# Expert blocks that add their rows into two HBM accumulators in turn, instead of one

## The chip, the core and the metric

The kernel runs on one core of a Trainium2 chip. The metric is the device time of one execution, in microseconds (us). A core has TensorE (PE in the profile; its weight loads are PEld), VectorE (DVE), ScalarE (ACT), GpSimd (POOL) and SyncE (SP), each with its own instruction stream, tied together by semaphores. Data moves between HBM and the on-chip memory (SBUF, 128 partitions) by DMAs, which SP and GpSimd issue; "SPq" and "POOLq" are their queues.

## What is computed

One layer of a decoder block on 1024 tokens of width 1024, in f32. The last part is a mixture of experts: each token goes to 8 of 64 experts of width 256, and the weighted results are added to a shared expert's.

```python
# x (1, 1024, 1024); adaLN, then three parallel mixers, one output projection
y = concat([diff_attention(...), rwkv7_time_mix(...), chunk_gmlp(...)]) @ w_out
x = x + g1 * rmsnorm(y, norm_post_mix)
h = rmsnorm(x, norm_pre_ffn) * (1 + sc2) + sh2
# mixture of experts: sigmoid scores, top 8 of 64 within 4 of 8 groups
for every block of rows of one expert e (tok: token numbers, w: their weights):
    hb = silu(h[tok] @ w1[e]) * (h[tok] @ w3[e])
    routed[tok] += (hb @ w2[e]) * w
shared = (silu(h @ ws1) * (h @ ws3)) @ ws2
x = x + g2 * rmsnorm(routed + shared, norm_post_ffn)
```

## The kernel before, in words

The program runs stages one after another, with a barrier between them: projection (`project`), attention (`attend`), the RWKV mixer (`rwkv`), and `norm_route_experts`, which does the output projection, the routing and the shared expert for 8 tiles of 128 tokens and then goes straight into `experts`.

**Attention.** It works through 32 items (4 heads x 8 query blocks). VectorE takes the row maxima, ScalarE the exponentials, TensorE the products; VectorE writes item i's result into `o[i % 2]` (L736, after waiting for the store of item i-2), and SP stores it to `ymix` (L646). Ahead of these stores SP issues the small constants of the next stage and the eight loads `p_mixed<-mixed` (L643). All of SP's DMAs go down one hardware queue (q1 in the profile).

**The accumulator.** `acc` is an HBM tensor of 1024 rows (and 128 spare ones). `norm_route_experts` stores the shared expert's rows there, so it needs no zeroing.

**The expert loop.** The tokens of each expert are cut into blocks of up to 128 rows. The number of blocks depends on the data; the last round of four may hold blocks beyond it, called phantom blocks here, whose indices are out of range and whose rows are skipped. Per block b:
- GpSimd gathers the token rows of block b+4 (`gathered<-h,idx`, L2377), and adds block b's 128 result rows into `acc` by an indirect DMA that adds (`acc<-y_rows,scatter_idx`, L2393). Before the latter it waits for `y_ready` (the rows are in SBUF) and for `y_out`, the landing of scatter b-1, since two scatter-adds to the same rows must not be in flight together.
- ScalarE splits expert weights into a high f32r part (L2411, L2419), computes the silu (L2423) and copies the result out of PSUM into `y_rows` (L2446, L2447), of which there are two; `y_free` tells it that scatter b-2 has landed.
- VectorE computes the low parts (L2470, L2479) and the gated activation (L2491).
- TensorE runs the products (L2546 up, L2568 and L2572 down) and the transposes.
- SP loads experts' weights, 3 MB each, into four slots (L2585, L2592; it tells ScalarE of their landing at L2345 and L2339).

**The tail.** When all scatters have landed, SP loads `acc` in 8 tiles (L2363). Per tile ScalarE squares and sums (L2453) and forms 1/rms; VectorE multiplies by the post-norm gain (L2519) and adds the scaled row to the residual (L2528); SP stores the result (L2366).

## Time and profile before

| | us |
|---|---|
| three runs | 1922.32, 1926.11, 1934.88 |
| median | 1926.11 |
| span of the profiled execution, first to last instruction | 1924.1 |
| TensorE / VectorE / ScalarE / GpSimd busy in it | 1746.1 / 1410.6 / 1137.8 / 465.8 |
| expert loop, first to last silu | 940.5 to 1892.2 |
| tail, from the acc loads on | 1896.35 to 1924.1 |

For the profiled execution the profile gives the span, not a separate device time; the median of the runs lies 2.0 us above that span. Busy time of an engine is a sum over the span and says nothing by itself of what the end waits for; a wait of an engine costs time only if somebody later waits for that engine. A row of waits names the engine and line that sat idle, and behind the arrow what ended the idle time. A row of a stretch gives its bounds and length, the busy time of PE, PEld, DVE, ACT and POOL with their instructions, PE's granted clock as a share of 2.4 GHz, the DMA engines' busy share, and GB/s. A group of instructions reads: its name and count, | busy time, mean ns | idle time before them and what ended most of it. "issue" means that nothing in the profile accounts for it.

### The profile page before, as it was taken

What the parts mean: (1) busy time and instruction counts of PE and PEld (TensorE: products, weight loads), DVE (VectorE), ACT (ScalarE), POOL (GpSimd) and SP (SyncE); (2) the same over time, 40 slices, a digit from 0 to 9 for tenths busy, and PEclk for the clock granted to TensorE, in tenths of its full rate; (3) what the DMA queues carried; (4) which work ended last, traced back from release to release, by engine and by line L of the source; (5) the groups of instructions that cost most, each with busy time, mean ns of one, the idle gap of its engine ahead of it and who ended that gap; (6) DMA issues with size and microseconds to landing.
All of it is one profiled execution on the core that took longest, in us unless ns stands there. A gap on an engine that the chain in (4) does not pass through costs nothing. (4 is left out here: it accounts for less than half of the span.)

```text
span 1924.1 us, 38146 instructions
## 1 busy us (share of the span) xinstructions
PE 1746.1 (91%) x10357; PEld 1353.5 (70%) x10358; DVE 1410.6 (73%) x2642; ACT 1137.8 (59%) x2188; POOL 465.8 (24%) x361
## 2 busy tenths in 40 slices
PE   3998999777599978998699999999999999999994
PEld 2787887555378756776577777777777677777773
DVE  6587651588478756666488888888888788888887
ACT  4411221477466543343477777777777677777776
POOL 0011100000022201336233333332333223333231
PEclk8999999999699978999799999999999999999997
DMA  9267610300200162428789978899888999899975
GB/s 358 82 197 208 199 53 28 130 16 17 93 6 8 33 232 77 111 79 173 243 266 294 298 220 277 252 311 332 266 260 292 315 302 284 259 285 300 316 233 194
DMA packets 132525, 380.04 MB, mean 198 GB/s; under 512 B 27365, under 2 KB 39998, under 8 KB 130380
## 3 DMA queue, kind: packets, MB, share of 16 engines
q1 hardware_dynamic: 97276, 288.36, 43.0%
q0 software_dynamic: 35168, 90.60, 19.5%
q8 instruction: 50, 0.82, 0.2%
q14 instruction: 31, 0.25, 0.0%
HBM read 333.82 MB, written 82.13 MB: 216 GB/s over the span
## 5 line engine op out<-in xcount | busy, mean ns | idle before, releaser
L2470 DVE TENSOR_TENSOR w_low<-w_experts,w_high 128x1024 fp32r<-128x1024 f32 x388 | 457.1, 1219 | 91.6 <-issue 63.4
L2411 ACT CAST w_high<-w_experts 128x1024 fp32r x390 | 390.0, 1049 | 94.8 <-issue 80.4
L2393 POOL DMA_INDIRECT acc<-y_rows,scatter_idx x96 | 185.0, 1927 | 604.8 <-DMA acc<-y_rows,scatter_idx 363.6
L2546 PE MATMUL rbank<-w_high,xT_high 128*128 128x512 f32 x776 | 314.7, 406 | 8.5 <-DVE xT_low L2485 8.5
L2546 PE MATMUL rbank<-w_high,xT_low 128*128 128x512 f32 x776 | 308.4, 397 | 0.0
L2546 PE MATMUL rbank<-w_low,xT_high 128*128 128x512 f32 x776 | 305.6, 394 | 0.0
L2568 PE MATMUL rbank<-w_experts,upper 128*128 x384 | 180.8, 593 | 1.9 <-DVE actT_low L2476 1.9
L2546 PEld LDWEIGHTS rbank<-w_high,xT_high 128*128 128x128 f32 x776 | 147.6, 190 | 40.2 <-DVE xT_low L2485 8.1
L2546 PEld LDWEIGHTS rbank<-w_high,xT_low 128*128 128x128 f32 x776 | 146.8, 189 | 33.4
L2546 PEld LDWEIGHTS rbank<-w_low,xT_high 128*128 128x128 f32 x776 | 147.4, 190 | 31.0
L2377 POOL DMA_INDIRECT gathered<-h,idx x96 | 137.5, 1432 | 44.5 <-issue 27.1
L2419 ACT CAST w_high<-w_experts 128x512 fp32r x192 | 110.3, 626 | 25.2 <-issue 22.5
L2479 DVE TENSOR_TENSOR w_low<-w_experts,w_high 128x512 fp32r<-128x512 f32 x192 | 123.2, 682 | 0.2
L2572 PE MATMUL rbank<-w_high,actT_high 128*128 128x512 f32 x192 | 113.9, 593 | 0.0
L2538 PEld LDWEIGHTS rbank<-ident,gathered 128*128 128x128 f32 x784 | 103.3, 192 | 11.1 <-DMA gathered<-h,idx 2.9
L1722 POOL DMA_INDIRECT lists<-ids,list_dest x64 | 70.0, 1094 | 165.3 <-DVE list_dest L1982 148.2
L525 PE MATMUL pbank<-w_in_high,hT_high 128*128 128x512 f32 x256 | 104.7, 409 | 2.2 <-DVE w_in_low L354 1.9
L2538 PE MATMUL rbank<-ident,gathered 128*128 128x128 f32 x784 | 104.0, 276 | 2.6 <-DMA gathered<-h,idx 2.6
L525 PE MATMUL pbank<-w_in_low,hT_high 128*128 128x512 f32 x256 | 102.3, 399 | 0.0
L525 PE MATMUL pbank<-w_in_high,hT_low 128*128 128x512 f32 x256 | 102.0, 398 | 0.0
L2568 PEld LDWEIGHTS rbank<-w_experts,upper 128*128 128x128 f32 x384 | 65.7, 191 | 48.0 <-issue 48.0
L932 POOL TENSOR_TENSOR r_k<-p_mixed,k 128x256 f32<-128x256 f32 x8 | 6.0, 747 | 341.3 <-DVE operands L1190 341.3
(445 smaller groups left out, 3611.7 us busy)
## 6 DMA issues: line engine op xcount, KB each, us to landing
w_experts<-in_exp_w SPq DMA_DIRECT2D x384, 512.0 KB
qT<-in_w_ada POOLq DMA_DIRECT2D x16, 1024.0 KB, 6.0
w_raw<-in_w_in SPq DMA_DIRECT2D x24, 512.0 KB, 6.8
w_ada<-in_w_ada SPq DMA_DIRECT2D x16, 512.0 KB, 15.1
p_mixed<-mixed SPq DMA_DIRECT2D x8, 512.0 KB, 8.4
w_out<-in_w_out SPq DMA_DIRECT2D x1, 4096.0 KB, 12.5
x_kept<-x SPq DMA_DIRECT2D x8, 512.0 KB
acc_tile<-acc SPq DMA_DIRECT2D x8, 512.0 KB, 7.1
```

Of the source, the lines that this page charges most:

```text
L525: q = mm(bank[u % RING][:], lhs, rhs, start=(k == 0 and i == 0), stop=(k == KC - 1 and i == 2))
L1722: pool.indirect_dma_start(flat, bass.IndirectOffsetOnAxis(ap=w.dest[:, n:n + 1], axis=0), ids[:, t:t + 1], None).then_inc(lists_out[t % 2] ...
L2377: pool.indirect_dma_start(xg[j][:], None, dr["h2"], bass.IndirectOffsetOnAxis(ap=idx[j][:], axis=0), bounds_check=S - 1, oob_is_err=False) ...
L2393: pool.indirect_dma_start(dr["acc"], bass.IndirectOffsetOnAxis(ap=sidx[j][:], axis=0), y[j % 2][:], None, bounds_check=S - 1, oob_is_err=F ...
L2411: act.copy(w13_s[par][0][:, which, k], w13[:, bass.ds(w, 1), which, k].squeeze(1)).then_inc(w_high, 1)
L2419: act.copy(w2_s[half][0], w2[:, bass.ds(w, 1), 1, half * BANK:(half + 1) * BANK].squeeze(1)).then_inc(d_high, 1)
L2470: dve.tensor_tensor(w13_s[par][1][:, which, k], w13[:, bass.ds(w, 1), which, k].squeeze(1), w13_s[par][0][:, which, k], ALU.subtract).then ...
L2479: dve.tensor_tensor(w2_s[half][1], w2[:, bass.ds(w, 1), 1, half * BANK:(half + 1) * BANK].squeeze(1), w2_s[half][0], ALU.subtract).then_in ...
L2538: q = pe.transpose(ps_x[k // 4][:, (k % 4) * P:(k % 4 + 1) * P], xg[j][:, 0:D].rearrange("p (c k) -> p k c", k=KC)[:, k, :], ident[:])
L2546: q = pe.matmul(ps_h[:].rearrange("p (a n) -> p a n", a=2), xT[a][:, k, :], w13_s[par][z][:, :, k, :], start=(k == 0 and m == 0), stop=(k ...
L2568: pe.matmul(ps_y[n][:], aT[:], w2[:, bass.ds(w, 1), 0, n * BANK:(n + 1) * BANK].squeeze(1), start=True, stop=False)
L2572: q = pe.matmul(ps_y[n][:], aT_s[a][:], w2_s[n][z], start=False, stop=(m == 2))
```

## The change

There are now two accumulators in HBM. Even blocks add to `acc`, which starts as the shared expert's rows; odd blocks add to a new `acc1`, which starts at zero. VectorE clears a tile of 128x1024 at the start of attention, and SP writes it eight times over `acc1`, behind the `p_mixed` loads. In the expert loop a scatter no longer waits for the one before it, only for the one before that, which goes to the same accumulator; GpSimd counts `y_free` up before it waits for `y_ready`. In the tail SP first loads `acc1`, once the odd scatters have landed, then waits for the even ones and for the last users of the memory that is reused (the last weight splits of ScalarE and VectorE, TensorE's last product), and loads `acc`. VectorE adds the two tiles, waits for the sum, and goes on as before.

```diff
--- before.py
+++ after.py
@@ -611,6 +611,7 @@
         o = [sb(f"o{b}", [P, P]) for b in range(2)]
         junk = sb("squares", [P, P])
         st = [sb(f"soft_stats{b}", [P, 12]) for b in range(4)]
+        zero = sb("zero_rows", [P, D])
         ps_long = ctx.enter_context(nc.psum_tensor("ps_long", [P, 2, S], F32))
         ps_short = ctx.enter_context(nc.psum_tensor("ps_short", [P, 2, S // 2], F32))
         ps_s = (ps_long, ps_short)
@@ -620,6 +621,7 @@
         s_mm, s_max, s_exp, a_ready, t_mm, t_read, o_mm, o_rstd, o_ready = (sem(n) for n in (
             "scores_mm", "scores_max", "scores_exp", "attn_ready", "attnT_mm", "attnT_copied", "o_mm", "o_rstd", "o_ready"))
         o_out, mixed_in = [sem(f"o_out{b}") for b in range(2)], sem("mixed_in")
+        zero_done, zero_out = sem("att_zero_done"), sem("att_zero_out")
         mixed = keep["mixed"]
         assert nc.sbuf_base <= MIXED_AT
 
@@ -641,12 +643,16 @@
             rwkv_constants(nc, io, dr, keep, sp)
             for c in range(NT):
                 sp.dma_start(mixed[c][:], dr["mixed"][c * P:(c + 1) * P, :]).then_inc(mixed_in, 16)
+            sp.wait_ge(zero_done, 1)
+            for t in range(NT):
+                sp.dma_start(dr["acc1"][t * P:(t + 1) * P, :], zero[:]).then_inc(zero_out, 16)
             for i, (h, n) in enumerate(ITEMS):
                 sp.wait_ge(o_ready, i + 1)
                 sp.dma_start(dr["ymix"][n * P:(n + 1) * P, h * P:(h + 1) * P], o[i % 2][:]).then_inc(o_out[i % 2], 16)
             for b in range(2):
                 sp.wait_ge(o_out[b], 16 * (N // 2))
             sp.wait_ge(mixed_in, 16 * NT)
+            sp.wait_ge(zero_out, 16 * NT)
 
         @block.scalar
         def _(act):
@@ -695,6 +701,7 @@
         def _(dve):
             step = Steps(dve, dve_step)
             tt, ts, stt = dve.tensor_tensor, dve.tensor_scalar, dve.scalar_tensor_tensor
+            dve.memset(zero[:], 0.0).then_inc(zero_done, 1)
             dve.memset(keep["rwkv"]["wa2"][64:128, BW:], 0.0)
             dve.memset(keep["rwkv"]["wa2"][0:64, 0:BW], 0.0)
 
@@ -2309,16 +2316,21 @@
     w_high, w_low, x_low = sem("w_high"), sem("w_low"), sem("x_low")
     aT_high, d_high, d_low = sem("aT_high"), sem("w2_high"), sem("w2_low")
     xg_in, idx_ready = keep["xg_in"], keep["idx_ready"]
-    x_mm, x_copied, xw_ready, up_mm, silu_done, act_ready, at_mm, aT_ready, dn_mm, y_ready, y_out, y_free = (
+    x_mm, x_copied, xw_ready, up_mm, silu_done, act_ready, at_mm, aT_ready, dn_mm, y_ready, y_free = (
         sem(n) for n in ("x_mm", "x_copied", "xw_ready", "up_mm", "silu_done", "act_ready",
-                         "at_mm", "aT_ready", "dn_mm", "y_ready", "e_y_out", "e_y_free"))
+                         "at_mm", "aT_ready", "dn_mm", "y_ready", "e_y_free"))
+    y_out, sums_of = [sem(f"e_y_out{j}") for j in range(2)], [dr["acc"], dr["acc1"]]
     TURNS = (BLOCKS + 3) // 4
+    slots_at = keep["parts_at"]
     post, x2 = keep["post2"], [keep["x2"][t // 4][:, t % 4, :] for t in range(NT)]
     acc_tile = [nc.alloc_sbuf_tensor_at(f"acc_tile{t}", [P, D], F32, offset=keep["acc_at"][t]) for t in range(NT)]
     acc_post = [nc.alloc_sbuf_tensor_at(f"acc_post{t}", [P, D], F32, offset=W_OUT_AT + t * D * 4) for t in range(NT)]
     squares = [nc.alloc_sbuf_tensor_at(f"acc_squares{n}", [P, D], F32, offset=half1 + n * D * 4) for n in range(2)]
+    acc1_at = [slots_at + n * D * 4 for n in (18, 19, 20, 21, 22, 23)] + [half1 + n * D * 4 for n in (2, 3)]
+    acc1_tile = [nc.alloc_sbuf_tensor_at(f"acc1_tile{t}", [P, D], F32, offset=acc1_at[t]) for t in range(NT)]
     f_st = nc.alloc_sbuf_tensor_at("f_stats", [P, NT, 3], F32, offset=keep["acc_at"][NT])
-    f_step, acc_in = sem("f_act_step"), [sem(f"acc_in{t}") for t in range(NT)]
+    f_step, acc_in, acc1_in = sem("f_act_step"), [sem(f"acc_in{t}") for t in range(NT)], [sem(f"acc1_in{t}") for t in range(NT)]
+    f_added, f_held = sem("f_added"), sem("f_held")
     f_rstd, posted, sums, outs = sem("f_rstd"), sem("f_posted"), sem("f_sums"), sem("f_out")
     def n_blocks(eng):
         return eng.value_load(tab[0:1, 2, E - 1:E], min_val=E, max_val=BLOCKS)
@@ -2358,9 +2370,19 @@
                 sp.dma_start(keep["x2"][half][:, t % 4, :], dr["x2"][t * P:(t + 1) * P, :]).then_inc(keep["x2_in"][half], 16)
         sp.wait_ge(dn_mm, sp.value_load(tab[0:1, 2, E - SLOTS + 1:E - SLOTS + 2], min_val=1, max_val=BLOCKS) + 1)
         sp.dma_start(keep["post2"][:], dr["rows"][:, 5 * D:6 * D].partition_broadcast(P)).then_inc(keep["post_in"], 16)
-        sp.wait_ge(y_out, n_blocks(sp) * 16)
+        nb = n_blocks(sp)
+        sp.wait_ge(y_out[1], nb // 2 * 16)
         for t in range(NT):
-            sp.dma_start(acc_tile[t][:], dr["acc"][t * P:(t + 1) * P, :]).then_inc(acc_in[t], 16)
+            sp.dma_start(acc_tile[t][:], dr["acc1"][t * P:(t + 1) * P, :]).then_inc(acc_in[t], 16)
+        sp.wait_ge(y_out[0], (nb + 1) // 2 * 16)
+        sp.sem_inc(f_held, 1)
+        sp.wait_ge(w_high, (nb + 3) // 4 * 16 + 10)
+        sp.sem_inc(f_held, 1)
+        sp.wait_ge(w_low, (nb + 3) // 4 * 16 + 8)
+        sp.sem_inc(f_held, 1)
+        sp.wait_ge(dn_mm, (nb + 3) // 4 * 4 + 1)
+        for t in range(NT):
+            sp.dma_start(acc1_tile[t][:], dr["acc"][t * P:(t + 1) * P, :]).then_inc(acc1_in[t], 16)
         for t in range(NT):
             sp.wait_ge(sums, t + 1)
             sp.dma_start(out[0][t * P:(t + 1) * P, :], x2[t]).then_inc(outs, 16)
@@ -2369,7 +2391,7 @@
     def gpsimd(pool):
         pool.wait_ge(tab_done, 1)
         nb = n_blocks(pool)
-        pool.sem_inc(y_free, 3)
+        pool.sem_inc(y_free, 2)
 
         def gather(n, j):
             pool.wait_ge(idx_ready, n + 1)
@@ -2386,13 +2408,14 @@
                     pool.wait_ge(x_mm, b + 1)
                     pool.wait_ge(xw_ready, b + 1)
                     gather(b + 4, j)
+                    pool.wait_ge(y_out[j % 2], (i * 2 + j // 2) * 16)
+                    pool.sem_inc(y_free, 1)
                     pool.wait_ge(y_ready, b + 2)
                     pool.sem_inc(held, 1)
-                    pool.wait_ge(y_out, b * 16)
-                    pool.sem_inc(y_free, 1)
-                    pool.indirect_dma_start(dr["acc"], bass.IndirectOffsetOnAxis(ap=sidx[j][:], axis=0), y[j % 2][:], None,
-                                            bounds_check=S - 1, oob_is_err=False, compute_op=ALU.add).then_inc(y_out, 16)
-        pool.wait_ge(y_out, (nb + 3) // 4 * 64)
+                    pool.indirect_dma_start(sums_of[j % 2], bass.IndirectOffsetOnAxis(ap=sidx[j][:], axis=0), y[j % 2][:], None,
+                                            bounds_check=S - 1, oob_is_err=False, compute_op=ALU.add).then_inc(y_out[j % 2], 16)
+        for j in range(2):
+            pool.wait_ge(y_out[j], (nb + 3) // 4 * 32)
 
     def scalar(act):
         act.wait_ge(tab_done, 1)
@@ -2449,7 +2472,7 @@
         f_after = Steps(act, f_step)
         act.wait_ge(w_low, (nb + 3) // 4 * 16 + 8)
         for t in range(NT):
-            act.wait_ge(acc_in[t], 16)
+            act.wait_ge(f_added, t + 1)
             f_after.then(act.activation(squares[t % 2][:], acc_tile[t][:], ACT.Square, accum_out=f_st[:, t, 0:1]))
             f_after.then(act.activation(f_st[:, t, 1:2], f_st[:, t, 0:1], ACT.Ln, scale=1.0 / D, bias=keep["eps"][:, 0:1]))
             act.activation(f_st[:, t, 2:3], f_st[:, t, 1:2], ACT.Exp, scale=-0.5).then_inc(f_rstd, 1)
@@ -2516,6 +2539,9 @@
 
         def times_post(t):
             dve.wait_ge(acc_in[t], 16)
+            dve.wait_ge(acc1_in[t], 16)
+            dve.tensor_tensor(acc_tile[t][:], acc_tile[t][:], acc1_tile[t][:], ALU.add).then_inc(f_added, 1)
+            dve.wait_ge(f_added, t + 1)
             dve.tensor_tensor(acc_post[t][:], acc_tile[t][:], post[:], ALU.mult).then_inc(posted, 1)
 
         times_post(0)
@@ -2702,6 +2728,7 @@
         "h2": nc.dram_tensor("h2", (S + P, D + E), F32).ap(),
         "lists": nc.dram_tensor("lists", (E * LISTS + 1, P), F32).ap(),
         "acc": nc.dram_tensor("acc", (S + P, D), F32).ap(),
+        "acc1": nc.dram_tensor("acc1", (S + P, D), F32).ap(),
         "ymix": nc.dram_tensor("ymix", (S, D), F32).ap(),
     }
     build(nc, io, out, dr)
```

What stands in each engine's stream, before and after. First SP in attention: `p_mixed` is loaded, `ymix<-o` are the 32 stores of attention's results. Before:

```order
L643 DMA p_mixed_2660<-mixed 128x1024
L643 DMA p_mixed_2661<-mixed 128x1024
L643 DMA p_mixed_2662<-mixed 128x1024
L646 DMA ymix<-o 128x128 [waits o_ready] x32
L596 UNCONDITIONAL_BRANCH [waits mixed_in,o_out1,o_out0]
L895 UNCONDITIONAL_BRANCH [waits barrier_Pool_Activation_PE_DVE_SP_release]
L904 DMA w_out<-in_w_out 128x8x1024 [waits rwkv_in]
```

and after:

```order
L645 DMA p_mixed_2661<-mixed 128x1024
L645 DMA p_mixed_2662<-mixed 128x1024
L648 DMA acc<-zero_rows 128x1024 [waits att_zero_done]
L648 DMA acc<-zero_rows 128x1024 x7
L651 DMA ymix<-o 128x128 [waits o_ready] x32
L596 UNCONDITIONAL_BRANCH [waits mixed_in,att_zero_out,o_out1,o_out0]
L902 UNCONDITIONAL_BRANCH [waits barrier_Pool_Activation_PE_DVE_SP_release]
L911 DMA w_out<-in_w_out 128x8x1024 [waits rwkv_in]
```

The eight writes of zeros stand between the last `p_mixed` load and the first store, and the stage's end waits for them too.

Then GpSimd in the expert loop, two of the four blocks of a round. The semaphores carry reused names here: `var_in` and `v_rstd` before are `y_ready` and `y_out`; after, `var_in` and `v_rstd` are the two `y_out` (even and odd), and `arg_ready` is `y_ready`. Before:

```order
L2377 DMA gathered_4435<-h,idx 128x1088 [waits idx_ready]
L2389 REGISTER_ALU
L2391 REGISTER_ALU [waits var_in]
L2393 DMA acc<-y_rows_7994,scatter_idx_8002 1152x1024 [waits v_rstd]
L2375 REGISTER_ALU [waits lam_exp,att_act_step]
L2377 DMA gathered_4436<-h,idx 128x1088 [waits idx_ready]
L2389 REGISTER_ALU
L2391 REGISTER_ALU [waits var_in]
L2393 DMA acc<-y_rows_7995,scatter_idx_8003 1152x1024 [waits v_rstd]
```

and after:

```order
L2399 DMA gathered_4446<-h,idx 128x1088 [waits idx_ready]
L2411 ISA
L2413 REGISTER_ALU [waits var_in]
L2415 DMA acc<-y_rows_8007,scatter_idx_8015 1152x1024 [waits arg_ready]
L2397 REGISTER_ALU [waits lam_exp,att_act_step]
L2399 DMA gathered_4447<-h,idx 128x1088 [waits idx_ready]
L2413 REGISTER_ALU [waits v_rstd]
L2415 DMA acc<-y_rows_8008,scatter_idx_8016 1152x1024 [waits arg_ready]
```

The scatter itself now waits for the block's rows alone, the landing of an older scatter is waited for ahead of that, at L2413, and that older scatter is the one of two blocks ago.

Last VectorE in the tail, where the waits again carry reused names. Before:

```order
L2519 TENSOR_TENSOR acc_post_8014<-acc_tile_8006,post_7971 128x1024 [waits yc_ready,pb_own_out2,var_in]
L2519 TENSOR_TENSOR acc_post_8015<-acc_tile_8007,post_7971 128x1024 [waits yc_out]
L2528 SCALAR_TENSOR_TENSOR x_kept_7972<-acc_post_8014,f_stats,x_kept_7972 128x1024 [waits bias_mm,bias_rows_ready,pb_own_out1]
L2519 TENSOR_TENSOR acc_post_8016<-acc_tile_8008,post_7971 128x1024 [waits act_step]
L2528 SCALAR_TENSOR_TENSOR x_kept_7972<-acc_post_8015,f_stats,x_kept_7972 128x1024 [waits bias_mm,bias_rows_ready,pb_own_out1]
```

and after:

```order
L2543 TENSOR_TENSOR acc_tile_8019<-acc_tile_8019,acc_tile_8037 128x1024 [waits sv_mm,table_done,pb_own_out0,arg_ready]
L2545 TENSOR_TENSOR acc_post_8027<-acc_tile_8019,post_7984 128x1024 [waits X_ready]
L2543 TENSOR_TENSOR acc_tile_8020<-acc_tile_8020,acc_tile_8038 128x1024 [waits bias_mm,yc_ready]
L2545 TENSOR_TENSOR acc_post_8028<-acc_tile_8020,post_7984 128x1024 [waits X_ready]
L2554 SCALAR_TENSOR_TENSOR x_kept_7985<-acc_post_8027,f_stats,x_kept_7985 128x1024 [waits A_mm,masked,pb_read]
L2543 TENSOR_TENSOR acc_tile_8021<-acc_tile_8021,acc_tile_8039 128x1024 [waits bias_rows_ready,yc_out]
```

A sum of two tiles (L2543) stands ahead of each product (L2545), and the product waits for it (`X_ready` is `f_added`).

## Rows read from the trace of the kernel before

**Rows 1.** The page, costliest groups: the expert loop's scatter-adds.
```profile
L2393 POOL DMA_INDIRECT acc<-y_rows,scatter_idx x96 | 185.0, 1927 | 604.8 <-DMA acc<-y_rows,scatter_idx 363.6
```

**Rows 2.** Busy time by engine over the expert loop, core 0.
```profile
945.00:1897.00 952.00, 943.16 (x4219) 723.77 (x4217) 786.73 (x1341) 732.38 (x1147) 320.49 (x191) 1.00 0.87 276
```

**Rows 3.** Who waited for whom, 1000 to 1850 us: total, times, longest.
```profile
POOL acc L2393 <- DMA acc<-y_rows,scatter_idx: 345.9, 56, 9.0
...
ACT w_high L2411 <- SPq L2345: 14.4, 5, 6.7
...
ACT y_rows L2446 <- POOLq L2392: 1.2, 1, 1.2
```

**Rows 4.** The silu, once a block: all of them, then four in the timeline.
```profile
L2423 ACT ACTIVATE act<-rbank x97: 365/385/400, 940.5 to 1892.2; 128x256 f32<-128x256 f32 x97
...
1000.79 0.39 ACT L2423 ACTIVATE act<-rbank 128x256 f32<-128x256 f32 x1 [0.88 <-PE rbank L2546]
...
1020.34 0.39 ACT L2423 ACTIVATE act<-rbank 128x256 f32<-128x256 f32 x1 [0.60 <-PE rbank L2546]
...
1493.07 0.39 ACT L2423 ACTIVATE act<-rbank 128x256 f32<-128x256 f32 x1 [0.25 <-PE rbank L2546]
...
1519.14 0.40 ACT L2423 ACTIVATE act<-rbank 128x256 f32<-128x256 f32 x1
```

**Rows 5.** GpSimd's timeline: start, us, instruction, idle before and releaser.
```profile
1047.99 2.12 POOL L2393 DMA_INDIRECT acc<-y_rows,scatter_idx  x1 [6.52 <-DMA acc<-y_rows,scatter_idx]
...
1058.49 1.94 POOL L2393 DMA_INDIRECT acc<-y_rows,scatter_idx  x1 [6.07 <-DMA acc<-y_rows,scatter_idx]
...
1889.49 2.28 POOL L2393 DMA_INDIRECT acc<-y_rows,scatter_idx  x1 [5.46 <-issue]
```

**Rows 6.** SP's DMAs of L643 and L646, each with its landing times.
```profile
L643 SPq DMA_DIRECT2D p_mixed<-mixed x8: 432/458/654, 360.2 to 364.1; - x8
...
DMA to landing us min/median/max: 5.6/8.4/10.8
...
L646 SPq DMA_DIRECT2D ymix<-o x32: 319/320/320, 368.0 to 495.5; - x32
...
DMA to landing us min/median/max: 1.6/1.6/7.1
```

**Rows 7.** Busy time in two stretches of attention; last: PEclk, DMA share, GB/s.
```profile
356.00:360.00 4.00, 1.80 (x4) 0.84 (x6) 2.26 (x11) 2.59 (x7) 0.00 (x0) 0.50 0.26 90
364.00:368.00 4.00, 3.23 (x24) 2.21 (x22) 2.71 (x8) 3.94 (x14) 0.00 (x0) 1.00 1.02 394
```

**Rows 8.** VectorE's timeline in attention.
```profile
350.83 0.27 DVE L698 MEMSET wa<- 64x256 f32 x1 [22.14 <-PEq L63]
...
352.79 0.70 DVE L709 TENSOR_TENSOR ps_long<-ps_long,bias 128x512 f32<-128x512 f32 x1 [1.32 <-PE ps_long L760]
353.52 2.29 DVE L710 TENSOR_REDUCE soft_stats<-ps_long 128x2 f32<-128x2048 f32 x1
...
375.57 0.35 DVE L736 SCALAR_TENSOR_TENSOR o<-ps_o,soft_stats,subln 128x128 f32<-128x128 f32 x1 [1.02 <-ACT soft_stats L679]
```

**Rows 9.** The tail: ScalarE, SP, VectorE, then landings of loads and out stores.
```profile
1895.22 1.99 ACT L2411 CAST w_high<-w_experts 128x1024 fp32r x2 [1.13 <-issue]
...
1896.35 3.76 SPq L2363 DMA_DIRECT2D acc_tile<-acc  x8
...
1901.69 2.36 DVE L2519 TENSOR_TENSOR acc_post<-acc_tile,post 128x1024 f32<-128x1024 f32 x2 [6.07 <-issue]
1904.52 1.28 DVE L2528 SCALAR_TENSOR_TENSOR x_kept<-acc_post,f_stats,x_kept 128x1024 f32<-128x1024 f32 x1 [0.47 <-ACT f_stats L2455]
...
1918.51 2.47 DVE L2528 SCALAR_TENSOR_TENSOR x_kept<-acc_post,f_stats,x_kept 128x1024 f32<-128x1024 f32 x2
...
DMA to landing us min/median/max: 4.6/7.1/9.8
...
DMA to landing us min/median/max: 2.6/2.7/4.9
```

## What I expect, before the run

> **What bounds the kernel now.** I read the page first, then the expert loop, then the two places outside it that the diff touches. The page's row for the scatter [rows 1] is tempting: GpSimd sits idle for 604.8 us before its 96 scatter-adds, 363.6 us of that until the previous scatter has landed. The stretch of the whole expert loop answers what that is worth [rows 2]: in 952 us TensorE is busy for 943.2, at the full clock, while GpSimd works 320 us. So the loop is TensorE's, and GpSimd's wait counts only where somebody waits for GpSimd. The waits of the loop [rows 3] show one such case: once, for 1.2 us, ScalarE waits for a y buffer to be released. A second row there is larger: five times, 14.4 us in all, ScalarE waits for SP to report an expert's weights.
>
> TensorE's own pace says what could be had at most. ScalarE's silu (L2423) comes once a block. Over two undisturbed blocks it advances from 1000.79 to 1020.34, 9.775 us a block; 97 of them run from 940.5 to 1892.2 [rows 4]. 96 blocks at 9.775 are 938.4 us, the stretch is 951.7: 13.3 us in the whole loop are lost to anything but the steady pace. 6.5 of them are in one place, 1493.07 to 1519.14 for two blocks, which is a spot where weights came late.
>
> **The loop, part by part.** Removed: the wait of scatter b for scatter b-1; now it waits for b-2 only, and y_free is counted before the wait for y_ready, not after. The y buffer of block b is free under the same condition as before (scatter b-2 landed), so ScalarE's copy gets nothing but the 1.2 us. A gather is issued right behind a scatter and is needed two blocks (19.5 us) later, so an earlier gather gains nothing. Two scatters may now be in flight. A scatter takes from issue to landing 10.5 us where the DMA engines are full (1047.99 to 1058.49, the second released by the first) and 6.9 us at the quiet end (issued 1889.49; SP, which waits for it, goes on at 1896.35) [rows 5]. That is about one block, so an overlap of two is short, and it moves the same bytes. Late weights come from full DMA engines; an earlier scatter competes with them as much as a later one. Bounds: from -13.3 us (all lateness gone) to +13.3 us (lateness doubled); I take 0, since the row nearest to the edit is the 1.2 us.
>
> **The zeroing in attention.** VectorE's memset of 128x1024 stands ahead of two of 64x256 at 0.27 us each. VectorE then idles 1.32 us for TensorE's first scores [rows 8]. Between the rate of those (4 times the columns, about 1.1 us) and that of a two-operand pass (1.2 us) it fits the idle time: 0. The eight 512 KB writes are another matter. SP issues them behind the eight p_mixed loads and ahead of every ymix<-o store, and all go down the same hardware queue. What this queue does is in [rows 6]: the p_mixed loads are issued from 360.2 to 364.1 and take up to 10.8 us, so the last lands near 374.9. The ymix<-o stores of 64 KB take 1.6 us in the median, but the longest 7.1: it is the first one, issued at 368.0, which lands at 375.1, right behind the loads. A small store waits for everything ahead of it.
>
> Now 8 x 524 KB = 4.19 MB stand ahead of it too. The rate: 394 GB/s moved in that stretch with the DMA engines at 1.02 [rows 7], 10.6 us; or from stores alone, 512 KB out in 2.7 us [rows 9] against 64 KB in 1.6 [rows 6], so 0.459 MB in 1.1 us = 417 GB/s, 10.1 us; if the quickest out store (2.6) is taken, 459 GB/s, 9.1 us. The first store then lands at 375.1 + 9.1 to 10.6 = 384.2 to 385.7.
>
> Who waits: VectorE writes item 2's o into the buffer of item 0 and waits for that store. It does this at 375.57 today [rows 8], 0.5 us after the landing. So VectorE stops for 8.6 to 10.1 us, say 9.3, with all its later work of attention queued behind; TensorE waits for that o in turn (a single ps_o bank) and ScalarE for TensorE. Attention is a lockstep of the three, so nothing makes it up. On top, TensorE idles long enough to lose its clock: at attention's start, after such an idle stretch, the granted clock is 0.50 (1.2 GHz) in 356 to 360 and back at 1.00 by 364 [rows 7]. TensorE is not the bound there (1.80 busy of 4 us), so 0 to 1.5 us; I take 0.5. Attention: +9.8 us (8.6 to 11.6). If the stores were not in one line, this would be 0.
>
> The Trainium skill (DMA: Bandwidth & Descriptors, "Queues, rings and completion order") says that descriptors are consumed in ring order, but that a later one may finish its write before an earlier one, and that only the semaphore's write lands after all earlier writes of its engine. Had the store's semaphore been free to pass too, the sum would be 9.8 us less; the 7.1 against 1.6 us agree with the Trainium skill.
>
> **The tail.** Today [rows 9] SP issues the acc loads at 1896.35, VectorE starts its first product at 1901.69, 5.3 us later, and from there it pauses only once: two products take 2.36 us and two multiply-adds 2.47, the last pair from 1918.51 to 1920.98; then 2.7 us for the last out store. The one pause is 0.47 us before the first multiply-add, for ScalarE's rstd. VectorE sets the end. The change adds, per tile, a sum of 128x1024 f32, of the same form as the product, 1.18 us (half of 2.36), and a wait for its own result. Such a self-wait is seen in attention: 352.79 + 0.70 ends at 353.49 and the waiting reduce starts at 353.52, 0.03 after the end [rows 8], where the two unwaited products overlap a little. I take 0.07 us for it: 1.25 us a tile, 8 x 1.25 = 10.0 us, all of it on the path. ScalarE has less to do per tile than VectorE even today, since it is waited for only once, and stays under cover.
>
> The start moves too. The acc1 loads go out when scatter 93 has landed, near 1879.8 + 6.9 = 1886.7, under cover of the last block. But the acc loads now come second and wait for scatter 94 and for ScalarE's last split of the phantom block, which ends at 1897.21 [rows 9]: at least 0.9 us later than 1896.35. And scatter 94, issued 1889.49, now shares the DMA engines with 4.19 MB of acc1 loads: its landing goes from 6.9 towards the 10.5 us of [rows 5], to 1900.0. Behind it the queue still holds acc1 tiles: today the issue of eight takes 3.8 us and a load up to 9.8, so about 13 us from the first issue to the last landing [rows 9], which puts their end near 1899.7 plus the share of the scatter. Between +0.9 and +5 us; I take +3.0. Less the 0.5 us that VectorE waits for the first rstd now. Tail: 10.0 + 3.0 - 0.5 = +12.5 us (10.0 to 16.0).
>
> The Trainium skill, same page and section, also says that each DMA engine takes turns between queues, a packet at a time. By that alone the scatter's rows pass soon and only the start's 3.0 would shrink towards 1, the sum by 2 us. The 10.5 us under full load speak for the larger value.
>
> **Sum.** 0 + 9.8 + 12.5 = 22.3 us. Against the profiled execution's span: 1924.1 to 1946.4; the median of the three runs lies 2.0 us above that span, which I keep: 1948.4 us, 1.2% slower.
>
> **Rivals.**
> *The lateness goes.* Scatters that start earlier finish before the next weights are asked for, and the 13.3 us of the loop come back: 1948.4 - 13.3 = 1935.1. That is within 1% of before, so not slower as far as a measurement of this kernel can tell. It decides from 3 us on. For it: 56 times between 1000 and 1850 us a scatter is held by its predecessor [rows 3]. Against: the bytes stay, and the stalls are where the DMA engines are full. 0.10.
> *The zeroing is hidden.* The writes go out faster or beside the loads, so that the first store is back by 375.6: 1926.1 + 12.5 = 1938.6. For it: the DMA share of attention is otherwise near 0. Against: the first store's 7.1 us. 0.14. With the rival above as well: 1925.3, 0.04.
> *Two scatters at once hurt the weights.* Their read-modify-writes take more of the DMA engines' turns just where SP's loads are late; lateness doubles: 1948.4 + 13.3 = 1961.7. 0.14.
> The forecast itself: 0.58, with its own range of 1926.1 + 18.6 to 1926.1 + 27.6, 1944.7 to 1953.7.
>
> **How the numbers follow.** About 1% (19.3 us, 1945.4) is what a measurement of this kernel can tell from no change; the three runs alone spread by 12.6 us. Slower by more: the forecast (0.58, of which 0.08 may fall below) and the third rival (0.14), with 0.02 off for that spread: 0.62. Within 1%: 0.36. Faster by more: 0.02, since even the two gains together give nothing. Range: down to the first rival at 1935, up to 1960, which leaves out the joint case and the far end of the third.
>
> **What would show it.** Attention: the first ymix<-o store lands near 385 instead of 375, the L736 row of item 2 (a new number after the change) carries an idle time near 9 us put down to that store, and the stage ends some 10 us later. Loop: silu to silu still 9.78 us where nothing disturbs, the whole near 952 us, GpSimd's wait for scatters nearly gone. Tail: VectorE's chain grows from 19.3 to about 29 us and starts about 3 us later against the last matmul. The prediction is wrong if the loop's length moves by more than 3 us, if VectorE does not stop in attention, or if the sums of two tiles hide under the landing of the loads.

## The result, and the profile after

The changed kernel takes 1944.95 us (median of 4 runs, 1941.43 to 1946.51) against 1926.34 for the kernel before in the same comparison (4 runs, 1922.32 to 1934.88). The ratio is 1.0096, 95% interval 1.0072 to 1.012: slower by 0.7 to 1.2%. The span of its profiled execution is 1942.7 us, 18.6 more than before.

The page after, for the scatter that answers to [rows 1]: the wait for the predecessor is gone, the idle time is not (606.1 against 604.8 us). GpSimd now waits for ScalarE's copy, that is, for work.

```profile
span 1942.7 us, 38142 instructions
...
L2415 POOL DMA_INDIRECT acc<-y_rows,scatter_idx x96 | 201.7, 2101 | 606.1 <-ACT y_rows L2470 566.8
```

The expert loop by engine, answering to [rows 2]: TensorE is still the bound, with 937.2 busy of 942 us at full clock.

```profile
957.00:1899.00 942.00, 937.18 (x4208) 721.27 (x4208) 784.92 (x1343) 737.43 (x1151) 308.47 (x191) 1.00 0.89 282
```

All silus of the loop, answering to [rows 4]. From first to last it is 941.7 us, where it was 951.7:

```profile
L2446 ACT ACTIVATE act<-rbank x97: 384/385/402, 957.5 to 1899.2; 128x256 f32<-128x256 f32 x97
```

Its waits, answering to [rows 3], over 1000 to 1870 us. No row any more has ScalarE wait for a y buffer, and the wait for weights is 10.9 us instead of 14.4. A larger change is VectorE's wait for the high parts that ScalarE splits off:

```profile
POOL acc L2415 <- ACT y_rows L2470: 518.9, 83, 10.3
...
ACT w_high L2434 <- SPq L2357: 10.9, 5, 4.5
...
DVE w_low L2493 <- ACT w_high L2434: 8.0, 6, 2.8
```

The same wait before, 1000 to 1850 us:

```profile
DVE w_low L2470 <- ACT w_high L2411: 24.0, 24, 5.4
```

Attention, answering to [rows 6 to 8]. First SP's loads (L645), the zeros (L648) and the stores (L651), each with its landing times:

```profile
L645 SPq DMA_DIRECT2D p_mixed<-mixed x8: 432/452/739, 355.1 to 359.2; - x8
...
DMA to landing us min/median/max: 5.7/8.2/10.5
...
L648 SPq DMA_DIRECT2D acc<-zero_rows x8: 430/604/1528, 359.7 to 365.1; - x8
...
DMA to landing us min/median/max: 11.2/13.9/14.7
...
L651 SPq DMA_DIRECT2D ymix<-o x32: 319/320/1107, 366.2 to 503.8; - x32
...
DMA to landing us min/median/max: 1.6/1.6/13.7
```

Then three stretches of 4 us (busy time of TensorE, its weight loads, VectorE, ScalarE and GpSimd; last the granted clock, DMA share, GB/s). In the first two no engine computes:

```profile
372.00:376.00 4.00, 0.00 (x0) 0.00 (x0) 0.00 (x0) 0.00 (x0) 0.00 (x0) 0.60 1.02 419
376.00:380.00 4.00, 0.00 (x0) 0.00 (x0) 0.00 (x0) 0.00 (x0) 0.00 (x0) 0.50 0.81 320
380.00:384.00 4.00, 3.38 (x12) 2.15 (x12) 3.76 (x6) 0.98 (x5) 0.00 (x0) 0.50 0.06 16
```

And VectorE's timeline (start, length, instruction, idle before it and what ended it):

```profile
348.01 2.29 DVE L717 TENSOR_REDUCE soft_stats<-ps_long 128x2 f32<-128x2048 f32 x1
...
366.18 0.34 DVE L743 SCALAR_TENSOR_TENSOR o<-ps_o,soft_stats,subln 128x128 f32<-128x128 f32 x1
...
380.05 0.35 DVE L743 SCALAR_TENSOR_TENSOR o<-ps_o,soft_stats,subln 128x128 f32<-128x128 f32 x1 [11.09 <-DMA ymix<-o]
...
384.53 0.35 DVE L743 SCALAR_TENSOR_TENSOR o<-ps_o,soft_stats,subln 128x128 f32<-128x128 f32 x1 [0.61 <-ACT soft_stats L685]
```

The first store, issued at 366.2, lands 13.7 us later, at 379.9, and VectorE's instruction of item 2 stands idle for 11.09 us until then; 1.02 of that was there before.

The tail, answering to [rows 9], as timelines: GpSimd's scatter 94, SP's two sets of loads, VectorE's first rows and its last.

```profile
1895.71 2.05 POOL L2415 DMA_INDIRECT acc<-y_rows,scatter_idx  x1 [6.42 <-ACT y_rows L2470]
...
1892.69 3.98 SPq L2376 DMA_DIRECT2D acc_tile<-acc  x8
1906.72 3.87 SPq L2385 DMA_DIRECT2D acc_tile<-acc  x8
...
1910.76 1.23 DVE L2543 TENSOR_TENSOR acc_tile<-acc_tile,acc_tile 128x1024 f32<-128x1024 f32 x1 [8.00 <-DMA acc_tile<-acc]
1912.02 1.23 DVE L2545 TENSOR_TENSOR acc_post<-acc_tile,post 128x1024 f32<-128x1024 f32 x1
1913.16 1.22 DVE L2543 TENSOR_TENSOR acc_tile<-acc_tile,acc_tile 128x1024 f32<-128x1024 f32 x1
1914.41 1.23 DVE L2545 TENSOR_TENSOR acc_post<-acc_tile,post 128x1024 f32<-128x1024 f32 x1
1915.56 1.28 DVE L2554 SCALAR_TENSOR_TENSOR x_kept<-acc_post,f_stats,x_kept 128x1024 f32<-128x1024 f32 x1
...
1937.09 2.48 DVE L2554 SCALAR_TENSOR_TENSOR x_kept<-acc_post,f_stats,x_kept 128x1024 f32<-128x1024 f32 x2
```

From last silu to the end of the last multiply-add it is 40.4 us (1899.18 to 1939.57), before 28.8 (1892.18 to 1920.98).

The chain of 18.6 us, stage by stage, from such marks in both traces (first row maximum of attention, last o, first expert silu, last silu, last multiply-add):

| stage | before | after | after, second profile (e5) |
|---|---|---|---|
| up to attention's first maximum | 353.5 | 348.0 | 348.1 |
| attention, to the last o | 141.6 | 155.4 | 155.1 |
| from there to the first silu | 445.4 | 454.1 | 447.3 |
| expert loop | 951.7 | 941.7 | 944.7 |
| tail, to the last multiply-add | 28.8 | 40.4 | 40.4 |

So about 14 us are lost in attention and 11.6 in the tail, and 7 to 10 come back in the loop, which I had taken at 0. Two stages move that the change doesn't touch, the first and the third; one more execution of each kernel (e1, e5) shows how much they move between executions of one kernel.

### The profile page after: what moved, and what is told of

Same layout as the page of the kernel before. It is cut to its first block, busy times and chain, and to the rows that moved or that the text cites. A ratio compares the mean times of both kernels' runs of the same rounds, so it can differ in the third digit from the quotient of the medians.

```text
span 1942.7 us, 38142 instructions
## 1 busy us (share of the span) xinstructions
PE 1745.7 (90%) x10357; PEld 1355.1 (70%) x10358; DVE 1420.6 (73%) x2651; ACT 1142.4 (59%) x2188; POOL 455.5 (23%) x361
## 4 chain that ended last, share of the span: by engine, by line
PE 52%; DMA 6%; DVE 2%; issue 1%; POOL 1%; ACT 1%; SPq 1%; ACTq 0%; DVEq 0%; POOLq 0%
PE rbank L2572 25%; PE rbank L2594 8%; PE rbank L2598 6%; PE rbank L2133 5%; PE rbank L2564 4%; DMA w_experts<-in_exp_w 3%; DMA lists<-ids,list_dest 2%; PE rbank L2172 1%; PE rbank L2585 1%; POOL lists L1729 1%; PE rbank L2219 1%; PE rbank L2203 1%; DMA acc<-y_rows,scatter_idx 1%; DVE acc_tile L2543 0%; DVE x_kept L2554 0%
## 5 line engine op out<-in xcount | busy, mean ns | idle before, releaser
L2415 POOL DMA_INDIRECT acc<-y_rows,scatter_idx x96 | 201.7, 2101 | 606.1 <-ACT y_rows L2470 566.8
L2502 DVE TENSOR_TENSOR w_low<-w_experts,w_high 128x512 fp32r<-128x512 f32 x192 | 123.4, 683 | 0.2
L2399 POOL DMA_INDIRECT gathered<-h,idx x96 | 108.5, 1130 | 46.8 <-issue 28.3
L2442 ACT CAST w_high<-w_experts 128x512 fp32r x192 | 110.2, 625 | 13.5 <-issue 10.8
## 6 DMA issues: line engine op xcount, KB each, us to landing
w_ada<-in_w_ada SPq DMA_DIRECT2D x16, 512.0 KB, 15.1
acc<-zero_rows SPq DMA_DIRECT2D x8, 512.0 KB, 13.9
```

The costliest lines, as they stand in the source:

```text
L2399: pool.indirect_dma_start(xg[j][:], None, dr["h2"], bass.IndirectOffsetOnAxis(ap=idx[j][:], axis=0), bounds_check=S - 1, oob_is_err=False) ...
L2415: pool.indirect_dma_start(sums_of[j % 2], bass.IndirectOffsetOnAxis(ap=sidx[j][:], axis=0), y[j % 2][:], None, bounds_check=S - 1, oob_is_ ...
L2442: act.copy(w2_s[half][0], w2[:, bass.ds(w, 1), 1, half * BANK:(half + 1) * BANK].squeeze(1)).then_inc(d_high, 1)
L2502: dve.tensor_tensor(w2_s[half][1], w2[:, bass.ds(w, 1), 1, half * BANK:(half + 1) * BANK].squeeze(1), w2_s[half][0], ALU.subtract).then_in ...
```

## The experiments

Stage times below are taken between the same marks. "Excess" is the loop's length less 96 blocks of 9.775 us.

**e1, the kernel before once more.** No edit.

> The kernel before, unchanged, looked at a second time. It tells how much the length of a stage varies from one profiled execution to the next, which the readings below need. If the loop's 951.7 us (first to last silu) in the first profile was ordinary, it is again within 3 us of that, with 10 to 14 us above the steady 9.775 us a block; if it was an unlucky execution, it is nearer the 941.7 of the changed kernel. The stretch from the last store of attention to the first silu (445.4 us) is the same within 2 us if the 454.1 of the changed kernel is due to the change, and moves by several us if it is the clock's chance.

Measured: one run of 1922.2 us, loop 947.5, from attention's end to the first silu 445.9. The loop is 4.2 us shorter than in the first profile and 9.1 us above the steady pace, just outside what I had called ordinary (within 3 us, and 10 to 14), so two profiles of one kernel can differ by 4 us there. The stretch of 445 us repeated itself.

**e2, the zeroing alone**, in the kernel before:

```diff
+            sp.wait_ge(zero_done, 1)
+            for t in range(NT):
+                sp.dma_start(dr["acc1"][t * P:(t + 1) * P, :], zero[:]).then_inc(zero_out, 16)
...
+            dve.memset(zero[:], 0.0).then_inc(zero_done, 1)
```

> The kernel before plus the memset and the eight writes of zeros to an accumulator that nobody uses: one accumulator in the loop, tail as before. Theory (the stores queue behind the zeros): VectorE stops about 11 us once, attention gets 10 to 14 us longer, and the kernel with it: 1936 to 1940 us. Rival (attention's delay in the changed kernel is mostly chance of the clock): the stop is there, the time rises by under 8 us. The loop stays at 950 us if the zeros have nothing to do with its gain.

Measured: 1938.8 us, ratio 1.0089 (1.0062 to 1.0116), 14.1 us over the runs of before beside it (1924.7). Attention 155.1 us, loop 949.8. The stop is there; the waits of attention put it down to the store:

```profile
DVE o L743 <- DMA ymix<-o: 10.2, 1, 10.2
```

The first theory holds, and the loop's length is that of the other kernels with one accumulator.

**e3, the loop alone**: the diff of `gpsimd` only; no zeros, and the tail loads `acc` alone, so the sums of the odd blocks are left out. Against the changed kernel, SP's part left out here:

```diff
-            act.wait_ge(f_added, t + 1)
+            act.wait_ge(acc_in[t], 16)
...
-            dve.wait_ge(acc1_in[t], 16)
-            dve.tensor_tensor(acc_tile[t][:], acc_tile[t][:], acc1_tile[t][:], ALU.add).then_inc(f_added, 1)
-            dve.wait_ge(f_added, t + 1)
```

> The changed loop alone: two accumulators in turn, no zeroing, and the tail loads and uses the even accumulator only, so the rows of the odd blocks are left out of the output. If the two scatters in flight are what shortened the loop: first to last silu near 942 us and the kernel about 10 us faster than before, 1915 to 1918 us. If the loop's gain was chance: 950 us, and 1924 to 1928.

Measured: 1919.9 us, ratio 0.9977 (0.9962 to 0.9992). It is faster, and the interval says so, but by 1.5 to 7 us, not by 10. The loop took 947.0 us in its profile.

**e4, the tail alone**: one accumulator in the loop, no zeros, and the tail of the changed kernel with x2 as the first tile, so the output has x2 added to it. The line for SP's first loads:

```diff
+            sp.dma_start(acc_tile[t][:], dr["x2"][t * P:(t + 1) * P, :]).then_inc(acc_in[t], 16)
```

> The changed tail alone: one accumulator in the loop as before, no zeroing; the tail waits, loads and adds as the changed kernel does, but the first eight loads take x2 as a stand-in for the second accumulator, so the output has x2 added to the routed sum. Sum of my terms: 10.0 for the additions, 3.0 for the later start, less 0.5: 1937 to 1939 us. If the early loads did not delay the scatter, the start moves by 1 and it is 1936.

Measured: 1936.6 us, ratio 1.0066 (1.0042 to 1.009), 11.9 us over before; from last silu to last multiply-add 41.3 us, 12.5 more than before. The time alone (8 to 17 us over before by its interval) can't tell 1936 from 1937 to 1939; the trace can. SP goes on 11.2 us after the issue of scatter 94 (1890.20 to 1901.35), and VectorE starts 12.5 us after the last silu instead of 9.5: the early loads do delay the scatter. The loop has 952.2 us, as with one accumulator before.

The three parts by themselves, 14.1 for the zeros, -4.8 for the loop (1919.9 against 1924.7) and 11.9 for the tail, add up to 21.2 us; the whole change costs 18.6. The difference of 2.6 us is within what these times are good for.

**e5, the changed kernel once more.** No edit.

> The changed kernel, unchanged, looked at a second time. Its first profile had a loop of 941.7 us (the loop alone with two accumulators: 947.0; four profiles with one accumulator: 947.5 to 952.3) and 454.1 us between attention and loop (the others 444.0 to 448.3). If both are chance, this one has a loop of 944 to 948 and 444 to 449 between; if they belong to the change, it repeats them within 2 us.

Measured: one run of 1940.5 us. The loop took 944.7 us, the stretch before it 447.3 (the table above). So most of the 454.1 in the first profile doesn't belong to the changed kernel as such, and some 3 us of the loop's gain don't either.

**e6, two accumulators, one scatter in flight**: e3 and one more wait, so the odd blocks' sums are left out here too.

```diff
                     pool.wait_ge(y_ready, b + 2)
                     pool.sem_inc(held, 1)
+                    pool.wait_ge(y_out[1 - j % 2], (i * 2 + (j + 1) // 2) * 16)
+                    pool.sem_inc(held, 1)
```

> As the loop alone (no zeroing, tail with the even accumulator only, so odd blocks are left out of the output), but a scatter also waits until the one before it, into the other accumulator, has landed: the new order of the release of y and two accumulators, without two scatters in flight. If the overlap made the loop 3 to 5 us shorter (947.0 against a mean of 950.3), the loop is back at 948 to 952 us and the kernel at the time of before. If it was the earlier release of the y buffers, it stays at 947 and 0.2% faster than before.

Measured: 1926.0 us, ratio 0.9992 (0.9972 to 1.0012): no gain over before can be seen, though this interval still overlaps that of e3. Its profile has a loop of 959.7 us, longer than expected; it is that of the slowest of its ten runs (1935.0 us), so the loop of a usual run should be shorter. The waits say what else one wait inline does. Over 1000 to 1870 us:

```profile
POOL acc L2403 <- DMA acc<-y_rows,scatter_idx: 337.4, 52, 8.6
...
ACT w_high L2422 <- SPq L2350: 19.8, 6, 7.2
ACT y_rows L2457 <- POOLq L2398: 18.3, 8, 3.8
```

GpSimd, held before scatter b, comes late to the release of the next y buffer, and ScalarE waits 18.3 us for it. So the second accumulator and the new order without overlap bring nothing that can be seen. Because e6 also releases y later, its 959.7 is not the price of the missing overlap alone; the table has the rest of the evidence.

The loop in all profiles, with the delays of more than 10.2 us from one silu to the next:

| kernels | loop, us | excess, us | delays over 10.2 us |
|---|---|---|---|
| one accumulator (before, e1, e2, e4) | 951.7, 947.5, 949.8, 952.2 | 13.3, 9.1, 11.4, 13.8 | 8, 7, 7, 10 |
| two, one in flight (e6) | 959.7 | 21.3 | 13 |
| two, overlapping (e3, after, e5, e7 to e11) | 947.0, 941.7, 944.7, 942.9, 943.4, 943.8, 943.8, 944.9 | 8.6, 3.3, 6.3, 4.5, 5.0, 5.4, 5.4, 6.5 | 3, 2, 2, 2, 2, 1, 2, 2 |

No value of the last row reaches one of the first, though the nearest two (947.0 and 947.5) are 0.4 us apart. The means are 950.3 and 944.0: 6.3 us, half of the lateness.

Over the whole loop, VectorE waits 22.1 to 28.9 us for ScalarE's high parts (25 to 29 times) in the four profiles with one accumulator and 8.8 to 13.3 us (6 to 9 times) in the eight with overlap. ScalarE's own wait for weights tells them apart less well: 15.1 to 23.1 against 11.7 to 16.8 us. For a y buffer it waits at most 4.9 us (e1) with one accumulator and never with overlap.

**e7, the zeros spread over attention**:

```diff
-            for t in range(NT):
-                sp.dma_start(dr["acc1"][t * P:(t + 1) * P, :], zero[:]).then_inc(zero_out, 16)
             for i, (h, n) in enumerate(ITEMS):
                 sp.wait_ge(o_ready, i + 1)
                 sp.dma_start(dr["ymix"][n * P:(n + 1) * P, h * P:(h + 1) * P], o[i % 2][:]).then_inc(o_out[i % 2], 16)
+                if i >= 4 and i % 3 == 1 and i // 3 - 1 < NT:
+                    t = i // 3 - 1
+                    sp.dma_start(dr["acc1"][t * P:(t + 1) * P, :], zero[:]).then_inc(zero_out, 16)
```

> The changed kernel with the eight writes of zeros issued one at a time behind every third store of attention, from the fifth store on, instead of all ahead of the first. If the 13.5 to 14 us of attention are the queue in front of the first store and what follows from it, attention is back to 141 to 143 us, VectorE has no stop near 10 us, and the kernel takes 1930 to 1933 us. If the memory traffic of the zeros itself costs attention time, part of the 14 us stays.

Measured: 1929.8 us, ratio 1.0021 (1.0002 to 1.0041). Attention 141.6 us, as without zeros. VectorE's timeline has item 2's o waiting 1.02 us for ScalarE, as before the change:

```profile
376.21 0.35 DVE L744 SCALAR_TENSOR_TENSOR o<-ps_o,soft_stats,subln 128x128 f32<-128x128 f32 x1 [1.02 <-ACT soft_stats L686]
```

The same 4.19 MB cost nothing where no store waits behind them. All of attention's loss is their place in the queue.

**e8, the sum done by DMAs**: e7 with the adding DMAs below in GpSimd's stream; SP's second set of loads and VectorE's additions are gone.

```diff
+        pool.wait_ge(y_out[0], (nb + 1) // 2 * 16)
+        pool.sem_inc(held, 1)
+        for t in range(NT):
+            pool.wait_ge(acc_in[t], 16)
+            pool.dma_start(acc_tile[t][:], dr["acc"][t * P:(t + 1) * P, :], accum_op=ALU.add).then_inc(acc1_in[t], 16)
```

> As e7, and the two accumulators are summed by the DMA: each tile of the even one is added by GpSimd's queue onto the loaded tile of the odd one, in place of the second load and VectorE's addition. If the tail's cost is VectorE's eight additions (10 us of 11.6), the tail falls to 28 to 32 us from last silu to last multiply-add (changed kernel 39.1, before 27.5) and the kernel to 1920 to 1926 us. If adding DMAs deliver a 512 KB tile in more than the 2.3 us that VectorE needs for one, they set the pace instead and the tail stays above 33 us.

Measured: 1932.2 us, ratio 1.0038 (1.0018 to 1.0058); tail 41.9 us. The rival was right: VectorE is freed and waits for DMAs. Its timeline in the tail:

```profile
1896.78 1.22 DVE L2540 TENSOR_TENSOR acc_post<-acc_tile,post 128x1024 f32<-128x1024 f32 x1 [12.41 <-DMA acc_tile<-acc]
1899.45 1.23 DVE L2540 TENSOR_TENSOR acc_post<-acc_tile,post 128x1024 f32<-128x1024 f32 x1 [1.44 <-DMA acc_tile<-acc]
...
1911.41 1.23 DVE L2540 TENSOR_TENSOR acc_post<-acc_tile,post 128x1024 f32<-128x1024 f32 x1 [1.39 <-DMA acc_tile<-acc]
...
1915.22 1.23 DVE L2540 TENSOR_TENSOR acc_post<-acc_tile,post 128x1024 f32<-128x1024 f32 x1 [1.39 <-DMA acc_tile<-acc]
```

and the DMA engines in 5 us of it:

```profile
1900.00:1905.00 5.00, 0.00 (x0) 0.00 (x0) 4.86 (x5) 3.31 (x9) 0.00 (x0) 0.50 1.06 210
```

A tile comes every 2.7 us at first, with the DMA engines at 1.06 and only 210 GB/s moved, where plain loads moved 394 [rows 7]. At the end, with the out stores running beside them (the first is issued at 1901.90), it is one every 3.8.

**e9, five of the sums on GpSimd**: e7, and on GpSimd, in place of VectorE's, `pool.tensor_tensor(acc_tile[t][:], acc_tile[t][:], acc1_tile[t][:], ALU.add)` for tiles 2, 4, 5, 6, 7.

> As e7 (zeros spread), and in the tail GpSimd, which has nothing to do there, adds tiles 2, 4, 5, 6 and 7 of the two accumulators; VectorE adds 0, 1 and 3. GpSimd's 128x256 f32 products took 0.75 us in the trace, so a tile of 128x1024 about 3.0 us, and each of its sums is ready before VectorE comes to it. If VectorE's additions are the tail's cost, last silu to last multiply-add falls from 40.2 to about 34 us and the kernel by 6 us against e7, to 1922 to 1925 us, level with the kernel before or slightly faster. If GpSimd and VectorE slow each other on their way to SBUF, the additions take over 3.6 us each, VectorE waits for them, and the tail stays at 37 us or more.

Measured: 1939.5 us against 1927.1 of before beside it, ratio 1.0068 (1.0048 to 1.0087); tail 44.7 us. This is the other branch, and harsher than I had put it. While GpSimd works, from 1900.57 to 1916.76, VectorE's instructions take 3.3 us instead of 1.2. The timelines of GpSimd and VectorE:

```profile
1900.57 16.19 POOL L2428 TENSOR_TENSOR acc_tile<-acc_tile,acc_tile 128x1024 f32<-128x1024 f32 x5 [6.67 <-DMA acc_tile<-acc]
...
1900.21 1.22 DVE L2556 TENSOR_TENSOR acc_tile<-acc_tile,acc_tile 128x1024 f32<-128x1024 f32 x1
1901.47 3.25 DVE L2558 TENSOR_TENSOR acc_post<-acc_tile,post 128x1024 f32<-128x1024 f32 x1
1904.65 3.35 DVE L2567 SCALAR_TENSOR_TENSOR x_kept<-acc_post,f_stats,x_kept 128x1024 f32<-128x1024 f32 x1
...
1914.48 3.35 DVE L2556 TENSOR_TENSOR acc_tile<-acc_tile,acc_tile 128x1024 f32<-128x1024 f32 x1
1917.87 1.23 DVE L2558 TENSOR_TENSOR acc_post<-acc_tile,post 128x1024 f32<-128x1024 f32 x1
```

GpSimd needs 3.24 us a tile (16.19 for five), near the 3.0 expected. VectorE gets through one instruction in the time of one of GpSimd's.

**e10, the zeros in one block behind the second store**:

```diff
                 sp.dma_start(dr["ymix"][n * P:(n + 1) * P, h * P:(h + 1) * P], o[i % 2][:]).then_inc(o_out[i % 2], 16)
+                if i == 1:
+                    for t in range(NT):
+                        sp.dma_start(dr["acc1"][t * P:(t + 1) * P, :], zero[:]).then_inc(zero_out, 16)
```

> The changed kernel with the eight writes of zeros in one block as before, but behind the second store of attention instead of ahead of the first. The queue then holds up the stores of items 2 and 3, which nobody needs before items 4 and 5, 7.8 us later in the first profile, so by the queue's order VectorE should stop for 1 to 4 us instead of 10, and attention take 143 to 147 us instead of 155. If it is the write traffic of 4.19 MB that slows attention, wherever it stands, attention stays at 150 or more. The stage before attention ended 5 us early in the three profiles with zeros ahead of the first store and in none of the seven others: if that belongs to the program, it shows whether the position matters.

Measured: 1938.1 us against 1927.1, ratio 1.005 (1.0029 to 1.0072). Attention 145.6 us, with one stop for a store in VectorE's timeline, of 3.3 us, at item 4:

```profile
380.39 0.35 DVE L744 SCALAR_TENSOR_TENSOR o<-ps_o,soft_stats,subln 128x128 f32<-128x128 f32 x1 [3.26 <-DMA ymix<-o]
```

The queue's order again gives the size: the same block, two stores later, and 10 of the 14 us are gone.

**e11, three sums on VectorE, five by DMAs**: e7, with e8's adding DMAs for tiles 3 to 7 only.

> As e7 (zeros spread), but in the tail only tiles 0 to 2 are summed by VectorE; tiles 3 to 7 of the even accumulator are added by DMAs of GpSimd's queue onto the loaded tiles of the odd one. In e8 such a DMA delivered a tile every 2.5 us at first and every 3.8 later, the first 16 us after the last silu; VectorE comes to tile 3 some 22 us after it and then needs 2.3 us a tile, so it should never wait for them: 5 x 1.25 = 6.2 us less than e7, 34 us from last silu to last multiply-add, and the kernel at 1922 to 1925 us if before is 1924.6, level with it or 0.1% faster. If the adding DMAs hold up the loads of tiles 0 to 2 or fall behind, the tail stays at 37 us or more and so does the kernel's disadvantage.

Measured: 1930.4 us against 1929.5 of before beside it, ratio 0.9999 (0.9978 to 1.0019). Tail 33.2 us, 7.0 less than e7; VectorE doesn't stop once it has begun, as its timeline and GpSimd's show:

```profile
1905.68 1.23 DVE L2554 TENSOR_TENSOR acc_tile<-acc_tile,acc_tile 128x1024 f32<-128x1024 f32 x1 [7.06 <-DMA acc_tile<-acc]
...
1914.07 1.28 DVE L2565 SCALAR_TENSOR_TENSOR x_kept<-acc_post,f_stats,x_kept 128x1024 f32<-128x1024 f32 x1
1915.27 1.22 DVE L2556 TENSOR_TENSOR acc_post<-acc_tile,post 128x1024 f32<-128x1024 f32 x1
...
1925.72 2.48 DVE L2565 SCALAR_TENSOR_TENSOR x_kept<-acc_post,f_stats,x_kept 128x1024 f32<-128x1024 f32 x2
...
1905.32 4.59 POOL L2422 DMA_DIRECT2D acc_tile<-acc  x5 [2.63 <-issue]
```

It is the best complete version of two accumulators, and level with the kernel before. None that computes everything was faster.

## Why the prediction held, and where it did not

The time (1948.4 against 1944.95), the side and the range (1935 to 1960) held. The sum behind them held less well: 0 + 9.8 + 12.5 = 22.3 us, of which the first was too high by 6 to 10 us and the second too low by 4, while the tail came out 0.9 under; and the two stages that the sum left out moved by -5.5 and +8.7 us in the profiled execution. All together make its 18.6. That the number came within 3.5 us is partly luck: a loop 10.0 shorter than forecast in that profile stands against 4.0 more in attention and 3.2 net in the two stages left out.

**The step that failed is the loop at 0.** I argued that late weights come from full DMA engines, that the bytes stay the same, and that an earlier scatter competes as much as a later one. Overlap gave 6.3 us in the profiles' means, and 4.4 us in e3's time (interval 1.5 to 7.3 by its ratio and 1924.7). It is the first rival, at half its price. Part of the argument did show: late weights remain with overlap (11.7 to 16.8 us of waits, without it 15.1 to 23.1). But an earlier scatter did not cost what it gained. The row that I took as nearest, 1.2 us for a y buffer, is one stage's wait; the first rival's own row, 56 scatters held by their predecessor, was the better sign. What happened is in [rows 5] already: 10.5 us from issue to landing where the DMA engines are full, against 9.775 us a block. In the first trace 59 scatters of the loop start when their predecessor has landed; they start 5.5 to 12.1 us behind it, the median is 10.4, and 40 of them are over 9.775. Scatters strictly one after another fall behind the pace there, and the gathers stand behind them on GpSimd. The table of loops shows that the kernels with overlap are the faster ones, and e6 that no gain can be seen without it; that the gain comes by way of this pace is my reading. I had called 10.5 "about one block" and should have seen on which side of the block it lies. How late scatters reach VectorE, whose waits for ScalarE changed most, no run here isolates.

**Attention, 9.8: the mechanism right, the size low.** The first store was to land near 385 in the first trace's time, that is 9.1 to 10.6 us later; counted from the first row maximum item 2's o came 10.0 us later (22.05 to 32.04). e7 and e10 show the queue as the cause: in e7 the same writes cost attention nothing. The term that was mis-sized is the 0.5 us for what follows: from item 2 to the last o it is 123.4 us instead of 119.5, 3.8 more. In that stretch the granted clock averages 0.87 and TensorE is busy 95.7 us, where it was 0.93 and 90.0. The rest of attention as one stretch, with two short ones in it, after:

```profile
380.00:504.00 124.00, 95.66 (x530) 64.09 (x530) 91.12 (x166) 81.91 (x291) 0.00 (x0) 0.87 0.06 16
...
392.00:400.00 8.00, 6.26 (x23) 4.28 (x23) 4.75 (x11) 5.59 (x21) 0.00 (x0) 0.58 0.03 8
424.00:432.00 8.00, 5.88 (x30) 4.67 (x31) 5.77 (x9) 4.97 (x15) 0.00 (x0) 0.71 0.06 16
```

The same rest before, and a short stretch in it:

```profile
376.00:496.00 120.00, 90.03 (x530) 59.89 (x530) 90.60 (x164) 82.36 (x295) 0.00 (x0) 0.93 0.06 17
...
388.00:396.00 8.00, 7.62 (x41) 5.08 (x42) 5.77 (x12) 5.40 (x19) 0.00 (x0) 0.79 0.06 16
```

The clock stands at 0.50, its lower level of 1.2 GHz, from 376 to 384 us, after TensorE had nothing to do from 372 to 380 (the stretches above), as [rows 7] had shown it at attention's start. Attention's start was back at 1.00 within 8 us; here it falls again, to 0.58 in 392 to 400 and to 0.71 in 424 to 432, when the stop is long over. Before, too, it falls, to 0.79 in 388 to 396 and in 452 to 460, but less deep. In e7, without the stop, attention's rest has 0.93 and the whole takes 141.6 us again.

The 3.8 us come in steps, which the `o` of each item shows, counted from the first row maximum and against before: item 2 is 10.0 us late, item 6 12.4, item 14 13.9 and the last 13.8. In e5 and e2, which have the same stop, it is 9.6 and 9.2 for item 2 and then 12.0, 13.5 and 13.5 in both; in e7 none is late by more than 0.1. Item 14 before and after:

```profile
424.62 0.35 DVE L736 SCALAR_TENSOR_TENSOR o<-ps_o,soft_stats,subln 128x128 f32<-128x128 f32 x1 [1.59 <-ACT soft_stats L679]
...
432.99 0.35 DVE L743 SCALAR_TENSOR_TENSOR o<-ps_o,soft_stats,subln 128x128 f32<-128x128 f32 x1 [3.08 <-ACT soft_stats L685]
```

So the later steps do follow from the stop: all three traces with the long one have them, e10 with its stop of 3.3 us has the one up to item 6 (from 2.7 to 3.8 us) and none at item 14, and e7 has none. The step at item 14 lies where the clock is low in those three (0.61, 0.82 and 0.79 in 428 to 436 in after, e5 and e2, where before has 1.00). That it is the clock that makes the steps is my reading.

The Trainium skill's account of ring order (DMA: Bandwidth & Descriptors, "Queues, rings and completion order") says that a semaphore's write lands only after all earlier writes of its DMA engine. It is borne out as far as these runs go: the store's semaphore came behind eight transfers ahead of it, 13.7 us after its issue.

**The tail, 12.5: held.** 11.6 us in both profiles of the changed kernel, 12.5 in e4. From the start of a sum to the start of its product it is 1.26 us (1910.76 to 1912.02), near the 1.25 of the sum. The start moves by 2.1 us instead of 3.0: from last silu to VectorE's first row it is 11.6 us, before 9.5. The early loads do delay scatter 94: it is issued at 1895.71 and SP goes on at 1906.72, 11.0 us later (11.2 in e4), which is the full DMA engines' 10.5 and not the 6.9 of quiet ones. Counted from the last silu SP goes on 3.4 us later than before (7.5 against 4.2), and 1.3 of that come back because VectorE starts 4.0 us behind SP instead of 5.3.

**Of the rivals:** "the lateness goes" came half true and is the largest of the differences that put the result 3.5 us under my number. "The zeroing is hidden" was wrong (e2). "Two scatters at once hurt the weights" was wrong in all eight profiles with overlap. The text named a loop that moves by more than 3 us as what would make it wrong: it moved by 10.0 from the first profile before to the first after and by 6.3 in the means, so on that count it was wrong. "Slower by over 1%" came out at 0.96%, just inside the other class.

**Left open.** The stage before attention ended at 346.5 to 348.8 us in five profiles (after, e2, e5, e9, e10) and at 353.2 to 354.7 in the other eight. Neither the zeros' place nor their presence sorts them: e9 has e7's attention and the other level. The stretch from attention's end to the first silu was 442 to 449 us in nine profiles and 452 to 456 in the other four (after, e9, e10, e11). Both sums hold parts of the 18.6 us that this study doesn't attribute.

## What to carry over

A store that frees a buffer waits for everything that its queue was given before: large writes that nobody needs soon belong behind or between such stores, not ahead. Compare a serial step's latency with the period of the loop where the resource is busiest, not with its average or its quiet end; 10.5 against 9.8 us is the likely source of 6 us here, although nobody seemed to wait for it. And a gain spread thinly over a loop must pay for what it adds at the ends, which lie bare on the path: here some 6 us gained against 25 lost, and with the best ends that I found (e11) still 4.4 lost, which leaves nothing that a measurement can tell.

## What the runs showed of the hardware that I had not expected

- While GpSimd adds f32 tiles of 128x1024 in SBUF at 3.2 us each, VectorE's instructions of two such tiles take 3.3 us instead of 1.2 (e9).
- A DMA that adds HBM rows onto SBUF moves 210 GB/s with all DMA engines busy, about half of a plain load (e8); a 512 KB tile takes 2.7 us, and 3.8 with out stores beside it.
- Issuing behind eight earlier transfers took longer: one of the eight zero writes took SP 1.53 us, where a p_mixed load took at most 0.74, and from the first to the last issue it was 5.4 instead of 4.1 us (after, L648 and L645).
